# The two gates of the merge stage: from one fp32 product each to three fp32r products of high and low parts

**Profiler page.** One profiled execution on the slowest core, in us unless ns is written; L12 is line 12 of the kernel. 1 busy time (PEld: TensorE's weight loads), 2 busy tenths in 40 slices (PEclk: granted clock), 3 DMA queues, 4 the chain that ended last, 5 costly groups with the idle time before them and its releaser, 6 DMA issues. The chain is left out here.

```text
span 3220.5 us, 61635 instructions
## 1 busy us (share of the span) xinstructions
PE 2833.6 (88%) x27002; PEld 2268.7 (70%) x27002; DVE 1125.5 (35%) x2463; ACT 951.1 (30%) x1798; POOL 381.1 (12%) x350
## 2 busy tenths in 40 slices
PE   6877694899999999999978999896999999999695
PEld 4666573556666666666655666596999999999685
DVE  2110202357777777777750101114111111111323
ACT  2110201255555555555540000004112211122212
POOL 0000000021111111111200000011121212111010
PEclk9878595899999999999979999998999999999797
DMA  3212103200110100100001101111111111111011
GB/s 139 84 61 79 53 14 118 97 23 6 30 33 3 34 26 10 34 20 17 14 6 66 42 21 42 60 46 40 40 46 39 46 39 39 46 39 46 30 39 64
DMA packets 57763, 139.19 MB, mean 43 GB/s; under 512 B 5040, under 2 KB 37040, under 8 KB 52432
## 3 DMA queue, kind: packets, MB, share of 16 engines
q1 hardware_dynamic: 53376, 112.89, 10.4%
q10 hardware_dynamic: 4176, 23.20, 2.1%
HBM read 119.54 MB, written 16.54 MB: 42 GB/s over the span
## 5 line engine op out<-in xcount | busy, mean ns | idle before, releaser
L1555 PE MATMUL psum<-hT,rkv_w 128*64 128x256 f32 (+1 forms) x3072 | 412.4, 395 | 10.3 <-DMA rkv_w<-in_w_pair 9.0
L1555 PEld LDWEIGHTS psum<-hT,rkv_w 128*64 128x64 f32 x3072 | 212.8, 138 | 114.7 <-issue 30.4
L130 PE MATMUL psum<-hT,merge_w 128*128 128x352 f32 x768 | 232.2, 463 | 12.4 <-DMA merge_w<-in_w_mix 12.4
L1877 POOL TENSOR_TENSOR ff_w_low<-ff_raw,ff_w_high 128x1024 fp32r<-128x1024 f32 x64 | 157.2, 2456 | 680.0 <-ACT ff_w_high L1872 680.0
L130 PEld LDWEIGHTS psum<-hT,merge_w 128*128 128x128 f32 x768 | 147.1, 192 | 95.5 <-issue 15.2
L153 PE MATMUL psum<-ff_high,ff_w_high 128*128 128x352 f32 x768 | 174.2, 336 | 38.7 <-DVE ff_low L2176 38.7
L2179 DVE TENSOR_TENSOR rwkv_out<-rwkv_out,psum 128x1056 f32<-128x1056 f32 x64 | 80.3, 1254 | 322.9 <-PE psum L153 322.9
L153 PE MATMUL psum<-h_high,ff_w_high 128*128 128x352 f32 x768 | 167.6, 326 | 13.1 <-DVE h_low L231 12.6
L153 PE MATMUL psum<-ff_low,ff_w_high 128*128 128x352 f32 x768 | 170.7, 332 | 0.0
L1872 ACT ACTIVATE ff_w_high<-ff_raw 128x1024 fp32r<-128x1024 f32 x64 | 67.4, 1053 | 349.2 <-PE psum L153 349.2
L153 PE MATMUL psum<-ff_high,ff_w_low 128*128 128x352 f32 x768 | 170.3, 330 | 0.0
(11 more groups left out here) (331 smaller groups left out, 5071.9 us busy)
## 6 DMA issues: line engine op xcount, KB each, us to landing
ff_raw<-in_w_ff SPq DMA_DIRECT2D x64, 512.0 KB, 3.5
merge_w<-in_w_mix SPq DMA_DIRECT2D x8, 1664.0 KB, 6.8
rkv_w<-in_w_pair SPq DMA_DIRECT2D x24, 512.0 KB, 4.1
rwkv_out<-in_kc ACTq DMA_DIRECT2D x4, 2048.0 KB, 13.4
ple_w<-in_w_ple SPq DMA_DIRECT2D x8, 640.0 KB, 3.9
rwkv_out<-in_xT SPq DMA_DIRECT2D x2, 2112.0 KB, 10.7
rwkv_out<-in_xT ACTq DMA_DIRECT2D x1, 4224.0 KB, 14.0
out_yT<-y SPq DMA_DIRECT2D x8, 528.0 KB, 3.1
```

What stands on the lines that cost most here:

```text
L130: last = nc.tensor.matmul(acc[:, n, 0:TT], w[:, k, :], x[:, k, n * TT:(n + 1) * TT], start=k == 0, stop=k == kt - 1)
L1555: mm = nc.tensor.matmul(ahead[half[a], 0:width(v)], w3[:, k, n * P + a * C:n * P + a * C + C], hT[:, k, cols(v)], start=k == 0, stop=k == ...
L1877: return nc.gpsimd.tensor_tensor(parts[1][:, s, :], raw[:, s, 0:KT * P], parts[0][:, s, :].bitcast(F32), ALU.subtract)
```

**Old kernel.**

| what | value |
|---|---|
| time, median of 3 runs | 3223.68 us (3222.36 to 3223.98) |
| profiled execution, its time | 3222.69 us |
| profiled execution, its span | 3220.5 us |
| TensorE busy in the span | 2833.6 us, 88% |
| VectorE, ScalarE, GpSimd busy | 35%, 30%, 12% |
| merge, first to last matmul | 1702.05 to 2073.83 us |

**Task.**

```python
h = rmsnorm(x, norm_mix)
z = h @ w_in                          # RWKV columns, attention q/k/v, and the gates
rwkv_out = rwkv_branch(...)           # 1024 wide
attn = dilated_attention(...)         # 256 wide
gates = sigmoid(z_gate)               # two blocks of 1024 columns
mixed = gates[:D] * (rwkv_out @ w_branch_rwkv) + gates[D:] * (attn @ w_branch_attn)
x = x + mixed @ w_out
x = x + square(relu(rmsnorm(x) @ w_ff1)) @ w_ff2
x = x + sigmoid(rmsnorm(x) @ w_ple_gate) * (p @ w_ple)
y = rmsnorm(x)
```

**Modification.** A new function, `merge_stage`, takes the place of `gated_stage` for the merge (which stays for the embedding). It does five things.

1. `hT` is split once, at the stage's start: ACT copies its 8 tiles rounded to fp32r (`merge_high`), DVE subtracts (`merge_low`).
2. The gate weights of each tile are split by ACT (high) and POOL (low) into one buffer per gate, and the gates are made with `split_product`, 72 fp32r matmuls each. The branches stay fp32 products.
3. A tile's weights come in two DMAs: gate 0 (512 KB), then the rest (1152 KB). ACT splits the gate weights of the next tile right behind the sigmoid that frees their buffer.
4. The merged sum is no longer split in this stage: DVE multiplies in place and writes the sum to `hT[:, t, :]`.
5. The projection splits that sum at its own start, into the same two tensors (ACT three tiles, then the first weights, then five tiles; DVE the low parts); the load of `x` goes from ACT's queue to SP's, behind the second weight load.

Both stages are written out instead of looped. Apart from this, the four counts of `sample_scores` are shared by the three attention groups instead of being made anew for each.

```diff
+def merge_stage(nc, top, w_src, psum, hT, parts, mixer, attn):
...
+            @block.sync
+            def _(sp):
+                for t in range(KT):
+                    pe_s.wait(sp, "branch1", t - 2)
+                    sp.dma_start(w[:, t % 2, 0:KT * P], w_src[t, :, 0:KT * P]).then_inc(first_in[t % 2], 16)
+                    sp.dma_start(w[:, t % 2, KT * P:], w_src[t, :, KT * P:]).then_inc(rest_in[t % 2], 16)
...
+                for t in range(KT):
+                    for b in range(2):
+                        split_s.wait(pool, f"high{b}", t)
+                        pool_s.done(f"low{b}", nc.gpsimd.tensor_tensor(w_parts[1][:, b, :], gate_w(t, b), w_parts[0][:, b, :].bitcast(F32), ALU.subtract))
...
+                def gated(t, b):
+                    pool_s.wait(pe, f"low{b}", t)
+                    if b:
+                        act_s.wait(pe, "gate0", t)
+                    else:
+                        act_s.wait(pe, "gate1", t - 1)
+                    weights = [m[:, b, :].rearrange("p (k c) -> p k c", k=KT) for m in w_parts]
+
+                    def ready(k):
+                        if t == 0 and b == 0:
+                            pe.wait_ge(low_done, k + 1)
+                    pe_s.done(f"gate{b}", split_product(nc, acc[0], weights, parts, KT, ready))
...
+                for t in range(KT):
+                    gated(t, 0)
+                    branch(t, 0, KT * P, mixer, KT)
+                    gated(t, 1)
+                    branch(t, 1, 3 * KT * P, attn, 2)
...
+                def weights(t, b):
+                    act.wait_ge((rest_in if b else first_in)[t % 2], 16 * (t // 2) + 16)
+                    pe_s.wait(act, f"gate{b}", t - 1)
+                    split_s.done(f"high{b}", nc.scalar.activation(w_parts[0][:, b, :], gate_w(t, b), ACT.Copy))
+
+                for k in range(KT):
+                    nc.scalar.activation(high[:, k, :], hT[:, k, :], ACT.Copy).then_inc(high_done, 1)
+                    if k == 1:
+                        weights(0, 0)
+                weights(0, 1)
+                for t in range(KT):
+                    for b in range(2):
+                        pe_s.wait(act, f"gate{b}", t)
+                        vec_s.wait(act, "add", t - 1)
+                        act_s.done(f"gate{b}", nc.scalar.activation(thirds(gate[:, b, :]), acc[0][:, :, 0:TT], ACT.Sigmoid))
+                        if t + 1 < KT:
+                            weights(t + 1, b)
...
+                    vec_s.done("add", nc.vector.tensor_tensor(hT[:, t, :], gate[:, 0, :], gate[:, 1, :], ALU.add))
...
 def residual_projection(...)
...
+                for t in range(KT):
+                    pool_s.wait(sp, "low", t - 2)
+                    sp.dma_start(raw[:, t % 2, :], w_src[t, :, :]).then_inc(w_in[t % 2], 16)
+                    if t == 1:
+                        sp.dma_start(x[:, :, :], x_src).then_inc(x_in, 16)
...
-                act.wait_ge(w_in[0], 16)
-                act.dma_start(x[:, :, :], x_src).then_inc(x_in, 16)
...
+                for k in range(KT):
+                    nc.scalar.activation(high[:, k, :], mixed[:, k, :], ACT.Copy).then_inc(high_done, 1)
+                    if k == 2:
+                        weights(0)
...
+                for k in range(KT):
+                    vec.wait_ge(high_done, k + 1)
+                    nc.vector.tensor_tensor(low[:, k, :], mixed[:, k, :], high[:, k, :].bitcast(F32), ALU.subtract).then_inc(low_done, 1)
```

More of the change, by code:

```diff
@@ L2014, in residual_projection @@
         parts = [ctx.enter_context(nc.sbuf_tensor(f"{name}_{n}", [P, 2, KT * P], F32R)) for n in ("high", "low")]
+        high, low = halves
         acc = [psum[:, 0:3, :], psum[:, 3:6, :]]
[L2016 to L2021, removed]
+        sem = lambda n: top.enter_context(nc.semaphore(f"{name}_{n}"))
+        turns = lambda n, names: Turns(sem(n), names)
+        w_in = [sem(f"w_in{s}") for s in range(2)]
+        pe_s, act_s, pool_s, vec_s = turns("pe", ["full"]), turns("act", ["high"]), turns("pool", ["low"]), turns("vec", ["add"])
+        x_in, high_done, low_done = sem("x_in"), sem("high_done"), sem("low_done")
         with nc.Block() as block:
@@ L2030, in _, with weights @@
             @block.scalar
             def _(act):
-                act_s.begin(act)
-                act.wait_ge(w_in[0], 16)
-                act.dma_start(x[:, :, :], x_src).then_inc(x_in, 16)
[L2035 to L2039, removed]
+                def weights(t):
+                    act.wait_ge(w_in[t % 2], 16 * (t // 2) + 16)
+                    pe_s.wait(act, "full", t - 2)
+                    act_s.done("high", split_high(nc, raw, parts, t % 2))
@@ L2041, in _ @@
+                for k in range(KT):
+                    nc.scalar.activation(high[:, k, :], mixed[:, k, :], ACT.Copy).then_inc(high_done, 1)
+                    if k == 2:
+                        weights(0)
+                for t in range(1, KT):
+                    weights(t)
             @block.gpsimd
             def _(pool):
[L2043 to L2047, removed]
+                for t in range(KT):
+                    act_s.wait(pool, "high", t)
+                    pool_s.done("low", split_low(nc, raw, parts, t % 2))
@@ L2049, in _, with ready @@
             @block.tensor
             def _(pe):
[L2051 to L2056, removed]
+                for t in range(KT):
+                    pool_s.wait(pe, "low", t)
+                    vec_s.wait(pe, "add", t - 2)
+                    def ready(k):
+                        if t == 0:
+                            pe.wait_ge(low_done, k + 1)
+                    pe_s.done("full", split_product(nc, acc[t % 2], [m[:, t % 2, :].rearrange("p (k c) -> p k c", k=KT) for m in parts], halves, KT, ready))
@@ L2058, in _ @@
             @block.vector
             def _(vec):
-                vec_s.begin(vec)
+                for k in range(KT):
+                    vec.wait_ge(high_done, k + 1)
+                    nc.vector.tensor_tensor(low[:, k, :], mixed[:, k, :], high[:, k, :].bitcast(F32), ALU.subtract).then_inc(low_done, 1)
                 vec.wait_ge(x_in, 16)
[L2062 to L2067, removed]
+                for t in range(KT):
+                    pe_s.wait(vec, "full", t)
+                    vec_s.done("add", nc.vector.tensor_tensor(thirds(x[:, t, :]), thirds(x[:, t, :]), acc[t % 2][:, :, 0:TT], ALU.add))
@@ L2233, in program @@
                 counts = prompt_counts(nc, ctx)
+                marks = [sem(f"sample_{n}") for n in ("k_new", "q_up", "full", "done")]
                 for g in range(GROUPS):
@@ L2263, in program @@
         with ExitStack() as c3:
-            mixed = r2(c3, "mixed", KT)
-            gated_stage(nc, ctx, "merge", ins["w_mix"], WMIX, [(KT, hT, KT, mixer), (KT, hT, 2, attn)], psum, None, mixed[0], False, low=mixed[1])
+            parts = r2(c3, "merge", KT)
+            merge_stage(nc, ctx, ins["w_mix"], psum, hT, parts, mixer, attn)
             x = mixer
-            residual_projection(nc, ctx, "proj", ins["w_out"], psum, mixed, x, ins["xT"])
+            residual_projection(nc, ctx, "proj", ins["w_out"], psum, hT, parts, x, ins["xT"])
         front.close()
```

52 lines of the change are left out of this document (44 added, 8 removed).

**Effect.** Run time went down by 1.5%.

The changed kernel takes 3176.14 us (median of 4 runs, 3173.17 to 3176.73) against 3223.83 (4 runs): ratio 0.9849, 95% interval 0.9832 to 0.9866. That is 47.7 us less; forecast were 42.5, range 3174 to 3190.

The account below looks back on a forecast made before the run. PE's list was taken to bound the merge, and the chain of barrier, load and split its borders. -40.8 + 0.9 - 2.6 = -42.5 us from 3222.69 gave 3180.2, with the median 1.0 above: 3181.2, range 3174 to 3190.

Parts of the forecast that it names:

- The gates: Merge: each gate product takes 11.65 us instead of 14.20, a tile 41.05 instead of 46.15, 40.8 us gained in 8 tiles.
- No wait in a tile: Merge tiles: PE waits for no split weights, 24.5 us of cover left for gate 0's chain; costed at nothing.
- the single buffer's chain: Merge, slower rival: PE waits each tile once sigmoid, load, copy and subtraction exceed 29.4 + 5 us; 3239, chance 0.03.
- The start of the merge: Merge's first matmul comes 7.79 us after the load's issue instead of 6.91, as in the projection: +0.9 us.
- The end of the merge: Border to the projection: splitting the sum moves behind the barrier, so SP's first projection load is issued earlier: -2.6 us.
- DVE and POOL at once: Both stage starts: the engines' subtractions exclude one another, 0 to +1.3 us at each border; taken as 0.
- the start's bound: Start of the merge: lower bound of 0 instead of +0.9, if SP, no longer setting up a loop, issues earlier.
- a ramp from the lower clock that is not paid: Lower edge of the range: allowance of 2.4 us for a start without the slow first product.
- the faster rival: Merge gates: weight loads between matmuls are hidden, a product takes 10.56 us, 17.4 less in all; 3164, chance 0.02.
- It does not do what it says: Merge rival: fp32r parts between fp32 branches run at 0.197 us each, only the borders gain; 3222, chance 0.03.

Follow-up runs that it names:

- e1: The changed kernel with the gates as fp32 products of a whole copy of `hT`, nothing split in the merge: 3215.76 us, ratio 0.9978.
- e5: The changed kernel with each POOL subtraction of gate weights made 8 or 11 times from the second tile on: 3174.58 and 3259.55 us.
- e4: The kernel before with merge and projection written out instead of looped, nothing else: 3222.24 us, ratio 0.9998.
- e8: The kernel before with the sum kept whole in the merge and the change's projection, gates in fp32: 3217.86 us, ratio 0.9984.
- e6: The changed kernel with shift store and projection's first weight load issued inside the merge, those weights split first: 3167.04 us, ratio 0.9836.
- e3: The kernel before with only the shared counts of `sample_scores`: 3222.21 us, ratio 1.0000.
- e0: The changed kernel run again with no edit: 3177.65 us, ratio 0.9857.
- e7: e6 with the projection's first weights also split in the merge's last tile, into gate 0's buffer: 3168.62 us, ratio 0.9830.

**Why the prediction was right, and where its sizes were off.**

**The gates.** Right: 40.8 foretold, 41.1 measured, a tile 41.00 for 41.05. The step that carried it was to take the rate from rows of the same instruction (72 in 11.65) and to check the seam between the two kinds of product in the earlier trace rows. e1 shows it from the other side.

**No wait in a tile.** Right, and the cover was no guess: 8 subtractions for one left PE untouched. The sum named the single buffer's chain as what would decide; e5 with 11 shows POOL's list deciding first, somewhere between the 38.85 us of subtractions a tile that were free and the 53.7 that were not.

**The start of the merge.** Wrong by 1.4: foretold +0.9, measured -0.6. The term was "issue 2079.64, ACT 2083.81", 4.17 us to ACT's copy, of which I took all for the load. In the projection before, ACT had first to issue the load of `x` behind the same wait:

```profile
2083.19 0.35 ACTq L2034 DMA_DIRECT2D rwkv_out<-in_xT  x1
```

That was 3.55 after the weight load's issue, and the copy came 0.62 later. In the merge ACT copies at once, 3.73 after the issue. The other 0.9 of it is that SP's first load came 2.21 after the store instead of 3.12. SP waits there for the store to land, which took 1.8 us in the change, 2.0 before and 2.1 in e4; behind the landing it needed about 0.4, 1.1 and 0.6. So writing the loops out, as e4 does alone, gives more than half of the 0.9, a faster store 0.2, and the small rest has no cause shown.

**The end of the merge.** Right in kind, 2.6 foretold and 3.1 measured; e8 gets 3.4 with the change's projection alone. DVE's last sum to SP's load took 0.26 instead of the 0.60 that I carried over, and e4 has 0.28 with the loops written out alone; PE then began 7.55 after that load instead of 7.79.

**DVE and POOL at once.** Right that it would not reach PE: POOL came 0.39 us after DVE's third subtraction had ended in the projection. It shows beside the path: DVE's six in the merge's start took 10.57 instead of 6 x 1.26 (one of them 2.54 and one 3.43 with POOL at work, the others 1.25), POOL's second in the projection 3.41 instead of 2.36. The Trainium skill, "SBUF — State Buffer", section "Who interferes with whom", has whichever comes second wait out the first; these rows and the start of e6 agree.

**The rest.** The medians differ by 47.7, the changed stretch by 44.7 (44.4 between e3 and e0). Some 3 us are left. The intervals of the ratio hold the stretch's gain as well: 0.9832 to 0.9866 of 3223.83 is 43.2 to 54.2 us less, e0's 0.9840 to 0.9874 of 3221.3 is 40.6 to 51.5. Beside e0, the same kernel again, the medians differ by only 43.6 (3221.3 against 3177.65), so the 3 us did not come again. With a scatter of 6 us between the profiles before the merge I count them as chance, though no run excludes a small real effect.

That the time lies in the range is in part luck. It came out 5.1 under the forecast of 3181.2, outside the 4 us to which the chance of 0.76 was given; 2.2 of that are the terms above and 3 this chance. The lower edge had been set by the start's bound, which came, and by a ramp from the lower clock that is not paid and a fifth of the faster rival, which did not: the merge's first gate took 14.15 to the start of branch 0, the later ones 11.9, so the ramp was paid. Without these two the edge would have been 3180.3, above the measured time.

The faster rival has no support: 0.161 to 0.162 us a matmul in the merge, as in the projection; no run shows what fills the 0.0151 that the prediction puts down to weight loads. The formula that it cites from the Trainium skill, "TensorE: Matmul & The Clock Gate", section "Back-to-back issue gap", stands there for a single matmul by itself, and these are a stream with a weight load each. "It does not do what it says" is refuted by the tile.

**What to carry to other kernels.**

Take the rate of a new product from rows of the same instruction and shape, and look for a place in the trace where the two kinds of product already alternate; the gain is then nearly arithmetic. For each new wait, write down what starts the chain and what PE does until it needs the result; and when a duration is carried from one border to another, list everything that the engine does between its two ends. A change of some us is better read as a stretch between two events around the edit than as a time.

**What the runs showed of the hardware.**

A DVE subtraction with two inputs from SBUF and a POOL subtraction that reads SBUF exclude each other also where it costs: at the projection's start the one that PE waits for took 2.54 us with POOL at work (e6) and 1.26 without (e7).

PE's earlier start in e7 was not all gain: it began 2.32 us earlier than in e6, but behind that its granted clock was 0.50 for 5.5 us instead of 3.7, and the stretch was 1.4 shorter.

And the same instructions, but for numbers in some waits, reached the store of the shift rows between 1689.1 and 1695.2 us in ten profiles.
